# A two-layer mixture-of-experts trunk: parameters on another queue, three zero matmuls, one expert matrix kept beside the ring, attention slots refilled at other points

## The edit

- The small parameters are issued on ScalarE's queue, no longer on SyncE's between the two halves of x.
- Behind the first half's transposes, TensorE runs three matmuls on zeros, whose output nobody reads.
- In each layer one down matrix of lot 6 (1 MB, `SPARE`'s second expert) no longer passes through the ring. It is loaded ahead of item 10, once the router's products are done, into a new tile and half of `uT`.
- To make room, the constants `strict` and `restart` leave their permanent tile. They are loaded for layer 1 alone, into slot 6.
- `gfinal`, which had that half of `uT`, goes into ring slot 3 as the last load.
- Slots 6 and 7 change places in the ring's order. The first items of slots 9, 5 and 7 (layer 0), and of slot 5 (layer 1), wait for earlier points of attention than its last output.

```diff
-RING_ORDER = (0, 1, 2, 9, 5, 6, 7, 8, 3, 4)
+RING_ORDER = (0, 1, 2, 9, 5, 7, 6, 8, 3, 4)
+SPARE = (LOTS - 2) * FIRST + FIRST - 1
...
+        spare = sb("spare", [P, D])
...
+        last_layer = area(6, 2 * TT * 512, [2 * BLK])
-        gfinal = view(uT, D, [D])
+        gfinal = area(OUT[0], 0, [D])
+        resident = (spare[:, :], view(uT, D, [D]))
...
+                if q in main and g == LOTS - 2:
+                    pe.wait_ge(sem("resident_landed"), 32 * (q.l + 1))
+                    downs[LOT - 1] = resident
...
-                    if l == DEPTH - 1 and i == ARENA:
+                    if i == ARENA:
                         for tt in range(TT):
                             B.read(sp, ("route", l, tt))
-                        sp.dma_start(gfinal, params[:, PAR_COLS - D:]).then_inc(sem("gfinal_landed"), 16)
+                        if l:
+                            A.spent(sp, ("expert", l - 1, SPARE))
+                        whole = w_down[l, (LOTS - 1) * LOT - 1].rearrange("(p j) d -> p j d", j=2)
+                        for j in range(2):
+                            sp.dma_start(resident[j], whole[:, j, :]).then_inc(sem("resident_landed"), 16)
                     A.room(sp, key)
-                    if i < ARENA and (s in (5, 6, 7, 8) or l == 0 and s == 9):
-                        B.read(sp, ("o", l, HEADS - 1))
+                    if i < ARENA:
+                        if s == 5:
+                            B.read(sp, ("s", l, 2 * HEADS - 1))
+                        elif s == 7 and l == 0:
+                            B.taken(sp, ("s", l, 2 * HEADS - 1))
+                        elif s == 9 and l == 0:
+                            B.taken(sp, ("s", l, HEADS - 1))
+                        elif s in (6, 7, 8):
+                            B.read(sp, ("o", l, HEADS - 1))
...
             sp.dma_start(h[:, 0, :], x[0, 0:P, :]).then_inc(sem("x0_loaded"), 16)
-            sp.dma_start(par[:, :], params[:, 0:PAR_COLS - D]).then_inc(sem("par_loaded"), 16)
             sp.dma_start(h[:, 1, :], x[0, P:, :]).then_inc(sem("x1_loaded"), 16)
...
+            for i in range(ITEMS):
+                if RING_ORDER[i % ARENA] == 6:
+                    A.spent(sp, ("expert", 0, i))
+            sp.dma_start(last_layer, consts[:, later:]).then_inc(sem("con_loaded"), 16)
             for i in range(2):
                 columns(("out", 1, i), 11 + i)
             expert_loads(1)
             more_rounds(1)
+            A.room(sp, "gfinal")
+            A.load(sp.dma_start(gfinal, params[:, PAR_COLS - D:]), "gfinal")
...
             act.dma_start(con[:, 0:P], consts[:, 0:P]).then_inc(sem("ident_loaded"), 16)
+            act.dma_start(par[:, :], params[:, 0:PAR_COLS - D]).then_inc(sem("par_loaded"), 16)
...
                     for half in range(2):
                         turn_half(l, "mix", tt, half)
+                    if l == 0 and tt == 0:
+                        for _ in range(3):
+                            mm(bank[7][:, 0:T], u[:, 0, 0:P], u[:, 0, 0:T], True, True)
```

More of the change, by code:

```diff
@@ L80, in shape_constants @@
     k2, k1 = t[None, :], q[None, :]
[L81 to L84, removed]
     freqs = (np.float32(10000.0) ** (-np.arange(0, ROPE, 2, dtype=np.float32) / np.float32(ROPE))).astype(np.float32)
@@ L92, in shape_constants @@
     parts["causal"] = np.concatenate([np.where(k2 <= p + P, 0.0, NEG), np.where(k1 <= p, 0.0, NEG)], 1)
+    parts["strict"] = np.concatenate([np.where(k2 < p + P, 0.0, NEG), np.where(k1 < p, 0.0, NEG)], 1)
+    restart = np.zeros((P, BLK))
+    restart[:, [T - 1, BLK - 1]] = 1.0
+    parts["restart"] = restart
     at, n = {}, 0
@@ L238, in trunk @@
         ring = A.t
-        kept = at["qrope"][0]
+        kept, later = at["qrope"][0], at["strict"][0]
         con = sb("con", [P, kept])
@@ L305, in c @@
             a, b = at[name]
-            return con[rows_, a:b] if b <= kept else first_layer[rows_, a - kept:b - kept]
+            if b <= kept:
+                return con[rows_, a:b]
+            return first_layer[rows_, a - kept:b - kept] if b <= later else last_layer[rows_, a - later:b - later]
         def pcol(name, k=None):
@@ L328, in trunk @@
             for i in range(ITEMS):
-                A.plan(("expert", l, i), RING_ORDER[i % ARENA], 2 if i < ITEMS - 2 else LOT)
+                A.plan(("expert", l, i), RING_ORDER[i % ARENA], 1 if i == SPARE else 2 if i < ITEMS - 2 else LOT)
+        A.plan("gfinal", OUT[0], 1)
         upto = []
@@ L849, in pe_lots @@
                     q.landed(pe, g, LOT + pair, it)
-                    downs.append(q.weights(g, LOT + pair).rearrange("p (e j n) -> p e j n", e=2, j=2))
+                    both = q.weights(g, LOT + pair).rearrange("p (e j n) -> p e j n", e=2, j=2)
+                    downs += [[both[:, e, j, :] for j in range(2)] for e in range(2)]
+                if q in main and g == LOTS - 2:
+                    pe.wait_ge(sem("resident_landed"), 32 * (q.l + 1))
+                    downs[LOT - 1] = resident
                 for hf in range(2):
@@ L855, in pe_lots @@
                             ins = mm_(bank[4 + hf][ce:ce + SLOTS, :], hT[:, j, ce:ce + SLOTS],
-                                      downs[e // 2][:, e % 2, j, hf * HALF:(hf + 1) * HALF], j == 0, j == 1)
+                                      downs[e][j][:, hf * HALF:(hf + 1) * HALF], j == 0, j == 1)
                             if hf == 1 and j == 1 and e == 1:
@@ L887, in down_columns, with expert @@
                         sp.dma_start(half[:, 1, e], four[e, :, :, HALF + FE:]).then_inc(landed, 16)
-            def expert(l, slot, g, j, landed):
+            def expert(l, slot, g, j, landed, kept_one=False):
                 if j < LOT:
@@ L898, in expert @@
                     for e in range(2):
+                        if kept_one and e:
+                            continue
                         i = g * LOT + 2 * (j - LOT) + e
@@ L918, in expert_loads @@
                     else:
-                        expert(l, A.slot(key), g, j, A.landed[s])
+                        expert(l, A.slot(key), g, j, A.landed[s], i == SPARE)
             def more_rounds(l):
@@ L955, in _ @@
             sp.dma_start(con[:, P:], consts[:, P:kept]).then_inc(sem("con_loaded"), 16)
-            sp.dma_start(first_layer, consts[:, kept:]).then_inc(sem("con_loaded"), 16)
+            sp.dma_start(first_layer, consts[:, kept:later]).then_inc(sem("con_loaded"), 16)
             columns(("in", 0, 2), 2)
@@ L1017, in _ @@
             spread(1)
-            pool.wait_ge(sem("gfinal_landed"), 16)
+            A.arrived(pool, "gfinal")
             pool.wait_ge(sem("left_added"), DEPTH)
@@ L1344, in masked @@
                         scale, add = HEAD_SCALE, c("strict")
+                        dve.wait_ge(sem("con_loaded"), 48)
                     if is_sb(l, n):
@@ L1464, in _ @@
             inverse(2 * DEPTH)
-            dve.wait_ge(sem("gfinal_landed"), 16)
+            A.arrived(dve, "gfinal")
             for tt in range(TT):
```

## The program it belongs to

```python
def chunk(args):
    xc, cc = args                       # tokens, gates (zero for experts not chosen)
    h = silu(einsum('nd,edf->nef', xc, w_gate)) * einsum('nd,edf->nef', xc, w_up)
    h = h * cc[..., None]
    return einsum('nef,efd->nd', h, w_down)
# per layer: h += mixer(rms_norm(h, norm_mix)); h += moe(rms_norm(h, norm_ffn)); at the end rms_norm(h, norm_final)
# layer 0 mixer: MLA heads | sliding-window heads; layer 1: block heads with a T5 bias | stick-breaking heads
```

## Where the time went without the edit

| | before |
|---|---|
| median of 3 runs | 695.64 us (695.18 to 697.16) |
| profiled execution, its own time | 698.69 us |
| span of the profiled execution | 696.9 us |
| mean granted TensorE clock | 0.947 |
| TensorE busy | 605.8 us, 87% |
| VectorE busy | 246.9 us, 35% |
| ScalarE busy | 122.1 us, 18% |
| bytes moved by DMA | 240.80 MB, mean 346 GB/s |

### One profiled run, no edit

The page is one execution under the profiler, slowest core; times in us unless marked ns, Lnnn a source line. Parts: engine busy times, 40 slices in busy tenths (PEclk is TensorE's granted clock), DMA queues, the critical chain, the costliest instruction groups (busy, mean ns, idle before and its releaser), DMA issues.

```text
span 696.9 us, 9007 instructions
## 1 busy us (share of the span) xinstructions
PE 605.8 (87%) x3654; PEld 342.4 (49%) x3654; DVE 246.9 (35%) x738; ACT 122.1 (18%) x296; POOL 16.3 (2%) x18
## 2 busy tenths in 40 slices
PE   8999899999984959597999999999999894775984
PEld 5888546644441414142885774447533441432422
DVE  2355833643324224031310515526244440404113
ACT  2034714210000000011302422314200000000013
POOL 1230000000000000000100000000000000000001
PEclk8999999999998879799999999999999997978899
DMA  9994349999999999999994133369999999999994
GB/s 334 422 394 148 150 158 423 369 424 421 420 421 420 422 421 419 418 420 375 420 404 178 73 121 122 121 261 424 376 419 421 420 420 421 423 420 418 419 403 157
DMA packets 38996, 240.80 MB, mean 346 GB/s; under 512 B 4160, under 2 KB 8752, under 8 KB 13728
## 3 DMA queue, kind: packets, MB, share of 16 engines
q1 hardware_dynamic: 36480, 232.78, 81.9%
q0 software_dynamic: 1792, 6.62, 2.6%
q10 hardware_dynamic: 672, 0.70, 0.3%
HBM read 239.01 MB, written 4.51 MB: 349 GB/s over the span
## 4 chain that ended last, share of the span: by engine, by line
PE 55%; DMA 22%; SPq 15%; DVE 5%; issue 1%; ACT 1%; DVEq 0%; ACTq 0%
PE bank L1484 32%; PE bank L730 21%; DMA ring<-in_up 19%; SPq L895 10%; SPq L901 2%; SPq L880 2%; DMA ring<-in_down 1%; PE bank L1495 1%; SPq L884 1%; DMA h<-in_x 1%; PE bank L1670 1%; DVE h L717 0%; PE bank L1672 0%; PE bank L1671 0%; DVE scratch L561 0%
## 5 line engine op out<-in xcount | busy, mean ns | idle before, releaser
L730 PE MATMUL bank<-ring,uT 128*32 128x512 f32 x1024 | 132.0, 659 | 58.5 <-DMA ring<-in_up 58.5
L730 PEld LDWEIGHTS bank<-ring,uT 128*32 128x32 f32 x1024 | 37.2, 119 | 145.3 <-issue 143.5
L1484 PE MATMUL bank<-uT,ring 128*128 128x256 f32 x400 | 91.7, 387 | 0.4 <-DVE uT L1254 0.4
L1484 PEld LDWEIGHTS bank<-uT,ring 128*128 128x128 f32 x400 | 76.6, 194 | 13.1 <-issue 2.5
L697 DVE TENSOR_TENSOR silhs<-silhs,bank 128x256 f32<-128x256 f32 x16 | 6.7, 422 | 187.7 <-ACT silhs L528 187.7
L730 PE MATMUL bank<-ring,hT 128*32 128x512 f32 (+1 forms) x544 | 58.9, 570 | 9.0 <-DVE hT L699 8.3
L730 PEld LDWEIGHTS bank<-sel,u 128*128 128x128 f32 x512 | 58.4, 192 | 13.6 <-issue 13.6
L730 PE MATMUL bank<-scratch,wT 128*128 128x512 f32 (+1 forms) x136 | 63.1, 588 | 0.2
L730 PE MATMUL bank<-sel,u 128*128 128x128 f32 x512 | 61.4, 278 | 1.1 <-DVE sel L659 1.1
L1484 PE MATMUL bank<-ring,u 128*128 128x512 f32 x128 | 57.8, 599 | 0.0
L717 DVE TENSOR_TENSOR h<-h,bank 128x512 f32<-128x512 f32 (+1 forms) x68 | 44.6, 656 | 16.3 <-PE bank L730 14.6
(11 more groups left out here) (175 smaller groups left out, 531.4 us busy)
## 6 DMA issues: line engine op xcount, KB each, us to landing
ring<-in_gate SPq DMA_DIRECT2D x64, 1024.0 KB, 23.2
ring<-in_up SPq DMA_DIRECT2D x64, 1024.0 KB, 25.0
ring<-in_down SPq DMA_DIRECT2D x56, 1024.0 KB, 19.7
ring<-in_stream SPq DMA_DIRECT2D x12, 2048.0 KB, 21.9
ring<-in_down SPq DMA_DIRECT2D x8, 512.0 KB, 20.2
ring<-in_down SPq DMA_DIRECT2D x16, 256.0 KB, 7.4
bias_rows<-short_rows POOLq DMA_DIRECT2D x2, 1536.0 KB, 26.9
ring<-bias_rows POOLq DMA_DIRECT2D x2, 1024.0 KB, 14.8
```

What stands on the lines that cost most here:

```text
L730: return nc.tensor.matmul(o, lhsT, rhs, start=start, stop=stop, **kw)
L1484: return carry(nc.tensor.matmul(o, lhsT, rhs, start=start, stop=stop, **kw))
```

## Forecast, written ahead of the run

The prediction took weight transfers at 419 GB/s to set the pace in both expert stages; 695.6 us less 5.0 for the kept matrix and 2 for the start gave 688.6 us, range 685.6 to 692.2.

## Timing with the edit

The kernel now needs 0.7% less time.

| | before | after |
|---|---|---|
| median | 695.52 us (695.12 to 698.32, 12 runs) | 690.64 us (689.75 to 694.23, 12 runs) |
| ratio to before | | 0.993, 95% interval 0.9915 to 0.9945 |
| profiled execution, its own time | 698.69 us | 693.13 us |
| its span | 696.9 us | 691.2 us |
| TensorE busy | 605.8 us | 603.3 us |

The kernel became faster by 4.9 us. A ratio here is not exactly the quotient of the two medians beside it; the two differ by up to 0.0015.

What follows compares the result with a forecast made beforehand.

Steps and rivals of the forecast that it cites:

- The term of 5.0 us for the kept matrix: Both expert stages: 1.05 MB per layer leaves the transfer-paced part at 419 GB/s, saving 2.5 us per layer, 5.0 us in all.
- The term of 2 us for the start: Kernel start: zero matmuls may keep the clock up or delay transposes about 1 us; weighed to 2 us saved, 0.4 us included.
- six microseconds at half clock: Kernel start: if the zero matmuls keep TensorE's clock up, about six microseconds at half clock save some 3 us.
- The 0.4 us for the second half of x: Kernel start: the parameters' issue of 0.42 us no longer stands ahead, so this half comes about 0.4 us sooner.
- The sooner refills by themselves are worth nothing: Attention slots refilled sooner only lengthen the full ring's pause before the first freed slot; by themselves they gain nothing.
- The final gain loaded last: End of the loads: 0.5 MB, 1.3 us behind the last weights, should land before its readers need it; worth nothing.

## Afterwards

### Why the prediction came out right, and which of its terms did not

**The cause.** The kernel is 4.9 us faster (695.52 to 690.64 us) because one 1.05 MB down matrix per layer is loaded ahead of the stretch in which the transfers set the pace. With this matrix put back into the ring and all else of the change kept, the kernel took as long as before (ratio 1.0001, interval 0.9986 to 1.0015). With this matrix kept and the rest of the change undone it was as fast as the whole change (ratio 0.9923, interval 0.9902 to 0.9944, against 0.993).

**The term of 5.0 us for the kept matrix: right.** It was computed as 1.05 MB at 419 GB/s, 2.5 us in each layer. The two profiled executions differ by 2.94 us in layer 0 and 2.53 us in layer 1 behind the start of the last lot but one, which is the lot that the matrix belongs to (lot 6), and by nothing between the token gathering and that start (158.98 and 158.99 us; 159.05 and 159.06 us). Of the 2.94 us, 2.67 us is the last up matrix that landed sooner; there the kernel before also had its clock fall to 0.50 behind a wait of 2.33 us for that matrix, and the changed kernel, which waited 0.93 us, had not. The expert stage moved 419 GB/s before and 420 GB/s after. The Trainium skill, page "DMA: Bandwidth & Descriptors", section "Where 436 GB/s comes from", puts the ceiling of the ports into SBUF at 435 GB/s; the trace's 420 GB/s lies 3% below it. Its figure of about 358 GB/s for what HBM delivers to a core is passed by this trace, and the measurement decides.

The prediction left one limit out. TensorE's own work from lot 6 on is almost as long as the transfers: before, it waited 2.6 us for them in that stretch of layer 1; after, 0.4 us. In layer 0 it waited 2.3 us before and 1.7 us after. By these waits a second matrix kept in the same way would find about that much left, not another 2.5 us in each layer, unless it left the stage ahead of lot 6. That was not tried.

**The term of 2 us for the start (the parameters moved, the zero matmuls, the clock kept up): mis-sized; it is about nothing.** It is the whole difference between the predicted 688.6 us and the measured 690.64 us; the predicted range was wide enough to hold the miss. With the start and the refills changed but the matrix in the ring, no gain was measured (ratio 1.0001). The prediction took six microseconds at half clock from the profiled execution of the kernel before and charged some 3 us for them. Two things were wrong with that.

First, that execution was not typical: its own time was 698.69 us, 3.2 us above the median of the kernel, and ten of twelve timed executions lay between 695.12 and 695.84 us. The granted clock fell to 0.50 behind an idle time of 1.83 us. The kernel with only the matrix kept has the same order of work and transfers at the start. In its profiled execution the idle time was 0.77 us, the clock stayed at 1.00, and the gathering of tokens began at 124.11 us, sooner than in every trace with the zero matmuls (124.76 to 127.55 us). How often the fall comes in executions that are only timed isn't known; the two of the twelve at 697.16 and 698.32 us may have it, which isn't shown.

Second, the zero matmuls did not fill the gap that they were counted for. They were priced into TensorE's wait for the second half of x. The parameters' move closed that wait by itself, and opened another, for the masks, which now stand behind the parameters on ScalarE's queue. The zero matmuls cover most of this new wait. Without them, all else of the change kept, TensorE waited 2.12 us for the masks, the clock fell to 0.50 behind that, and the kernel took 692.75 us (ratio 0.9954, interval 0.9938 to 0.997). With neither the zero matmuls nor the move, and the attention slots refilled at the old points too, it took 690.96 us. So by the medians the two parts of the start make up for each other: the move without the zero matmuls costs about 2 us, and the zero matmuls win it back. The intervals overlap a little, so the size of either part stays open.

In the profiled execution of after, the clock's gain at the start was also lost 110 us later. The clock stood at 0.50 from about 117 to 123 us, with TensorE busy throughout. The matmuls that only keep the clock up then took 7.34 us instead of 4.56 us, so that a lead of 2.3 us at the end of attention came down to 0.2 us at the gathering. This execution was 2.5 us above the median of its kernel, so it isn't typical either. Of the five traces with the zero matmuls three have a fall at 116 to 117 us with TensorE busy, but in the other two of the three the same matmuls took 6.25 us and the way from the end of attention to the gathering was only 0.45 us longer than before (17.49 against 17.04 us). The two traces of experiments without the zero matmuls have no fall there, nor has the one of before. The trace does not show why it fell. The Trainium skill, page "TensorE: Matmul & The Clock Gate", section "What's actually happening", says that the gate goes by recent activity in a window that runs freely and doesn't start anew with the kernel. That the same stretch of work costs the clock in one execution and not in the next fits it.

An attempt to take the clock-keeping work off the path, 6 matmuls in place of 10, only made TensorE idle for 2.00 us, the clock fell behind that, and the kernel took 692.45 us (ratio 0.9937).

**The 0.4 us for the second half of x: too small, and spent.** The issue came 0.46 us sooner (1.65 to 1.19 us), but the landing 2 us sooner (about 8.1 to 6.1 us). TensorE made no use of it: behind the zero matmuls the transposes of that half started at 8.28 us, before at 8.12 us. The parameters also moved the masks' transfer back on the other queue, and TensorE waited 0.89 us for them. With the parameters put back the wait was gone, the projection started 1.0 us sooner in the trace, and the timed ratio was the same (0.9933, interval 0.9912 to 0.9954).

**"The sooner refills by themselves are worth nothing": right by themselves, but incomplete.** With the matrix in the ring, loading the weights into attention's slots sooner gained nothing. The prediction also said that the kept matrix goes into the pause ahead of the first freed slot, when the ring is full and no load can start. That pause was, by the DMA share, under 2 us long in layer 0 (0.74, 0.12 and 0.95 in the three slices from 132 to 135 us), and the load takes 2.5 us. With the refills at the old points and the matrix kept, the pause disappeared, and the stretch from the token gathering to lot 6 grew from 158.99 to 160.49 us in layer 0 and from 159.06 to 159.69 us in layer 1. So the refills make the room that the kept matrix uses. Over the whole expert stage less of it is left, 0.5 and 0.9 us, as TensorE then waits less behind lot 6. The kernel with the refills at the old points took 692.04 us (ratio 0.9953, interval 0.9936 to 0.9971); its interval touches that of the whole change, and the kernel with the matrix alone, which has the old points as well, was as fast as the whole. How many tenths this room is worth in timed runs stays open.

**The final gain loaded last: right.** Its wait appears nowhere in the chain of waits of after.

### What to carry to other kernels

Where transfers set the pace of a stage, a load that leaves the stage is worth its bytes divided by the measured rate, here 2.5 us per MB, as long as the pause ahead of the stage has room for it and the compute behind the removed load is not itself the limit. Read both from the trace before counting: the length of the pause, and the compute engine's remaining waits for transfers behind the place where the load was. A saving that rests on a clock level seen in one profiled execution should be discounted when that execution's own time lies above the median. When one part of a change fills a gap of an engine, look first whether another part of it closes that gap or opens a new one: here the move of a small load did both.

### What was not expected of the hardware

- The granted clock fell to 0.50 while TensorE was busy: 0.64 at 116 to 118 us and 0.50 at 118 to 120 us, behind router products 36 columns wide (32 records, with four transposes between, from 113.1 to 118.0 us). In the trace with fewer clock-keeping matmuls the same products in the same order left it at 1.00.
- The length of an idle time did not decide by itself whether the clock fell behind it. It fell behind 1.83 us (kernel before, start), 2.33 us (before, last lot of layer 0), 2.12 us (no zero matmuls), 2.00 us (fewer clock-keeping matmuls) and 2.83 us (matrix alone, a lot's start at 549.51 us). It stayed at 1.00 behind 1.91 us (before, last lot of layer 1), 2.22 us (matrix in the ring, last lot of layer 0) and 2.65 us (refills at the old points, a lot's start at 550.21 us), and behind 0.77 and 0.89 us.
